# MLP: the second group's weight sums before the strip's drain, and bias, relu and square on ScalarE

**Profiler page.** The page is one execution under the profiler, slowest core; times in us unless marked ns, Lnnn a source line. Parts: engine busy times, 40 slices in busy tenths (PEclk is TensorE's granted clock), DMA queues, the critical chain, the costliest instruction groups (busy, mean ns, idle before and its releaser), DMA issues.

```text
span 2663.8 us, 40298 instructions
## 1 busy us (share of the span) xinstructions
PE 2625.3 (99%) x14301; PEld 2262.6 (85%) x14301; DVE 1903.8 (71%) x2031; ACT 1403.6 (53%) x1621; POOL 39.8 (1%) x31
## 2 busy tenths in 40 slices
PE   9999999999999999999999999999999999999999
PEld 8888888888888888888888878878888888888888
DVE  7788876544454658778887987997666666666667
ACT  5767765444444545444444545587554444444444
POOL 0000000000000100000000001000000000000000
PEclk9999999999999999999999999999999999999999
DMA  7555555555655555556565564544555555555554
GB/s 262 183 182 189 189 188 192 199 181 189 202 198 198 172 178 174 191 178 204 173 195 183 189 197 155 171 142 132 177 190 189 189 189 189 189 188 189 189 189 168
DMA packets 133891, 494.15 MB, mean 186 GB/s; under 512 B 14864, under 2 KB 15376, under 8 KB 133776
## 3 DMA queue, kind: packets, MB, share of 16 engines
q1 hardware_dynamic: 133776, 492.62, 56.2%
HBM read 490.46 MB, written 2.10 MB: 185 GB/s over the span
## 4 chain that ended last, share of the span: by engine, by line
PE 85%; DVE 7%; ACT 3%; issue 3%; DMA 1%; DVEq 0%; SPq 0%; ACTq 0%
PE ps_b L464 22%; PE ps_a L464 14%; PE ps_b L475 11%; PE ps_a L475 7%; PE ps_a L574 4%; PE ps_a L575 4%; PE ps_a L573 4%; PE ps_b L573 4%; PE ps_b L575 4%; PE ps_b L574 4%; DVE w_lo L1552 2%; ACT w_hi L1017 1%; DMA w_raw<-w_dram 1%; DVE tlo L1576 1%; PE ps_b L954 1%
## 5 line engine op out<-in xcount | busy, mean ns | idle before, releaser
L1552 DVE TENSOR_TENSOR w_lo<-w_raw,w_hi 128x1024 fp32r<-128x1024 f32 (+1 forms) x908 | 1117.9, 1250 | 606.8 <-ACT w_hi L1017 597.8
L1017 ACT ACTIVATE w_hi<-w_raw 128x1024 fp32r<-128x1024 f32 (+1 forms) x908 | 966.7, 1075 | 1108.6 <-PE ps_b L464 210.2
L464 PE MATMUL ps_b<-xx,w_hi 128*128 128x512 f32 x1632 | 395.2, 393 | 5.7 <-DVE xx L1869 2.3
L464 PEld LDWEIGHTS ps_b<-xx,w_hi 128*128 128x128 f32 x1632 | 300.1, 189 | 68.7 <-issue 5.8
L475 PEld LDWEIGHTS ps_b<-xx,w_lo 128*128 128x128 f32 x1632 | 208.4, 192 | 6.9
L475 PE MATMUL ps_b<-xx,w_lo 128*128 128x256 f32 x1632 | 211.4, 283 | 0.0
L464 PE MATMUL ps_a<-x,w_hi 128*128 128x512 f32 x704 | 165.9, 390 | 0.0
L464 PE MATMUL ps_b<-x,w_hi 128*128 128x512 f32 x704 | 165.5, 390 | 0.0
L464 PE MATMUL ps_a<-xx,w_hi 128*128 128x512 f32 x672 | 163.7, 392 | 0.0
L464 PEld LDWEIGHTS ps_b<-x,w_hi 128*128 128x128 f32 x704 | 130.8, 188 | 26.2
L464 PEld LDWEIGHTS ps_a<-x,w_hi 128*128 128x128 f32 x704 | 130.7, 188 | 26.1
(11 more groups left out here) (367 smaller groups left out, 4159.0 us busy)
## 6 DMA issues: line engine op xcount, KB each, us to landing
w_raw<-w_dram SPq DMA_DIRECT2D x836, 512.0 KB, 3.3
w_raw<-w_dram SPq DMA_DIRECT2D x72, 640.0 KB, 4.0
zz<-x_dram SPq DMA_DIRECT2D x8, 256.0 KB, 5.0
x_res<-x_dram SPq DMA_DIRECT2D x4, 512.0 KB, 4.4
out_dram<-res SPq DMA_DIRECT2D x3, 512.0 KB, 2.8
out_dram<-res SPq DMA_DIRECT2D x4, 128.0 KB, 2.1
const<-const_dram SPq DMA_DIRECT2D x1, 449.0 KB, 6.2
prm<-prm_dram SPq DMA_DIRECT2D x1, 308.0 KB, 6.7
```

The lines of the kernel that those rows point to most:

```text
L464: last = nc.tensor.matmul(group[:, j, :], w_hi[:, r, o * P:o * P + P], moving(src, at + k), start=begins and k == 0, stop=not begins and k ...
L1017: act.activation(w_hi[:, r, 0:width], w_raw[:, r, 0:width], ACT.Copy).then_inc(hi_done, 1)
L1552: dve.tensor_tensor(w_lo[:, r, 0:width], w_raw[:, r, 0:width], w_hi[:, r, 0:width].bitcast(F32), ALU.subtract).then_inc(lo_even if r % 2 = ...
```

**Starting point.**

| | before |
|---|---|
| time, median of 3 runs | 2662.54 us |
| the profiled execution's own time | 2665.61 us |
| its span | 2663.8 us |
| busy over the span: TensorE, VectorE, ScalarE | 2625.3, 1903.8, 1403.6 us |
| MLP, 890 to 1580 us: TensorE, VectorE, ScalarE busy | 668.16, 553.16, 338.41 us of 690.00 |
| one rounding (w_hi) and one low half (w_lo) of 128x1024, as the trace shows them in the MLP | 1.06 and 1.22 us |

**Computes.**

```python
h = layer_norm(ALPHA * h + mix_out, ln1_g, ln1_b)
ff = jnp.square(jax.nn.relu(jnp.einsum('bsd,df->bsf', h, mlp_w1) + mlp_b1))   # 2048 -> 8192
ff_out = jnp.einsum('bsf,fd->bsd', ff, mlp_w2) + mlp_b2                       # 8192 -> 2048
h = layer_norm(ALPHA * h + ff_out, ln2_g, ln2_b)
```

**Patch.** On VectorE, the four sums of a group are cut in two functions: `two_sums` (two sums of 512 columns) and `two_more` (the other two, 1024 columns in one instruction). The second group's `two_sums` now stand in `strip_end`, ahead of the add that empties the strip's banks; `two_more` stays at the head of `group_end`. The add is one instruction of 1024 columns without the bias. Bias, relu and square move to ScalarE (`squared`): four activations of 256 columns and one of 1024, issued behind the roundings of the second group's quad. `ff_high` and `ff_low` of the last pair's first strip move a little later in the list.

```diff
+            def squared(i, k):
+
+                act.wait_ge(strip_out, outs(E_MLP + 2 * i + k + 1))
+                for j in range(SN):
+                    last = act.activation(hid[:, k, j, :], hid[:, k, j, :], ACT.Relu,
+                                          bias=prm[:, ds(COL["b1"] + 4 * k + j + 8 * i, 1)])
+                last.then_inc(hid_relu, 1)
+                act.wait_ge(hid_relu, 2 * i + k + 1)
+                act.activation(hid[:, k, :, :], hid[:, k, :, :], ACT.Square).then_inc(ff_made, 1)
+
-            def group_end(q, n):
+            def group_end(q, i, k, n):
 
                 split_group(n + 1, q + 1, 0)
                 t_high(n + 1, 1)
                 splits(q + 1, N8, (2, 3))
+                squared(i, k)
                 splits(q + 2)
...
-            def mixed_pieces(n, q, r0, buf):
+            def two_sums(n, q, r0, buf):
...
                 dve.wait_ge(raw_in[r0], 16 * q + 16)
                 dve.wait_ge(raw_in[r0 + 1], 16 * q + 16)
                 dve.tensor_tensor(odd[:, 0:512], even[:, 0:512], odd[:, 0:512], ALU.add).then_inc(t1_made, 1)
                 if not (isinstance(n, int) and n < 2):
                     dve.wait_ge(t_used, n - 1)
                 dve.wait_ge(t1_made, n + 1)
-                own.done(dve.tensor_tensor(made[:, 0:512], odd[:, 0:512], odd[:, 512:N8], ALU.subtract))
-                own.need()
+                return own.done(dve.tensor_tensor(made[:, 0:512], odd[:, 0:512], odd[:, 512:N8], ALU.subtract))
+
+            def two_more(r0, buf, second):
+
+                even, made = w_raw[:, r0, 0:N8], t_raw[:, buf, :]
+                own.need(second)
                 dve.tensor_tensor(made[:, 512:1536].rearrange("p (h c) -> p h c", h=2),
...
-            def activated(e, i, k, group):
+            def summed_strip(e, k, group):
 
                 dve.wait_ge(half_out, e + 1)
-                for j in range(SN):
-                    ins = dve.scalar_tensor_tensor(hid[:, k, j, :], group[:, j, 0:S],
-                                                   column("b1", 4 * k + j + 8 * i), half[:, j, :], ALU.add, ALU.add)
-                ins.then_inc(strip_out, 1)
-
-            def squared(e, k):
-                dve.wait_ge(strip_out, outs(e))
-                dve.scalar_tensor_tensor(hid[:, k, :, :], hid[:, k, :, :], 0.0, hid[:, k, :, :], ALU.max,
-                                         ALU.mult).then_inc(ff_made, 1)
+                dve.tensor_tensor(hid[:, k, :, :], group[:, :, 0:S], half[:, :, :], ALU.add).then_inc(strip_out, 1)
...
             def strip_end(q, i, k, n):
 
-                e = E_MLP + 2 * i + k
                 los(q + 2, N8, (0, 1))
-                mixed_pieces(n, q + 2, 2, 0)
+                two_more(2, 0, two_sums(n, q + 2, 2, 0))
                 lo(q + 2, 2)
-                activated(e, i, k, GB)
+                two_sums(n + 1, q + 3, 0, 1)
+                summed_strip(E_MLP + 2 * i + k, k, GB)
                 lo(q + 2, 3)
-                squared(e + 1, k)
                 t_low(n, 0)
 
             def group_end(q, pair, n, done):
 
-                mixed_pieces(n + 1, q + 1, 0, 1)
+                two_more(0, 1, None)
                 los(q + 1, N8, (0, 1))
                 t_low(n + 1, 1)
                 los(q + 1, N8, (2, 3))
```

More of the change, by code:

```diff
@@ L239, in build @@
         t1_made, t_made, t_hi, t_lo, t_used = (sem(n) for n in ("t1_made", "t_made", "t_hi", "t_lo", "t_used"))
-        s_made, s_hi, s_lo = sem("s_made"), sem("s_hi"), sem("s_lo")
+        hid_relu, s_made, s_hi, s_lo = sem("hid_relu"), sem("s_made"), sem("s_hi"), sem("s_lo")
         q_zero, q_out, q_kept = sem("q_zero"), sem("q_out"), sem("q_kept")
@@ L1306, in next_inputs_of, with mlp @@
                 act.activation(s_hi_of, half[:, :, :], ACT.Copy).then_inc(s_hi, 1)
-            def mlp(i):
+            def mlp(i, between=None):
                 q, n = 8 * i + 80, 4 * i - 2
-                group_end(q, n)
+                group_end(q, i + 1, 0, n)
+                if between is not None:
+                    between()
                 splits(q + 3)
                 strip_end(q + 2, E_MLP + 2 * i + 3, 1, None, n + 2)
-                group_end(q + 4, n + 2)
+                group_end(q + 4, i + 1, 1, n + 2)
             splits(76)
@@ L1318, in _ @@
             splits(77)
+            squared(0, 0)
             splits(78)
             halves(E_MLP + 1, 4 * 76 + 8, GA)
+            squared(0, 1)
             next_inputs_of(0)
@@ L1335, in _ @@
             splits(82, N8, (2, 3))
+            squared(1, 0)
             splits(83)
             strip_end(82, E_MLP + 3, 1, None, 0)
-            group_end(84, 0)
+            group_end(84, 1, 1, 0)
             next_inputs_of(1)
@@ L1346, in _ @@
                 strip_end(8 * i + 94, E_MLP + 2 * i + 6, 0, i + 2, 4 * i + 6)
-            ff_high(ff_last, 7, 0)
-            mlp(6)
+            mlp(6, lambda: ff_high(ff_last, 7, 0))
             ff_high(ff_last, 7, 1)
@@ L1943, in add_sums @@
                 add_tokens(2 * pair + nn, sums_of(nn), None, None)
-            def mixed_pieces(n, q, r0, buf):
-                even, odd = w_raw[:, r0, 0:N8], w_raw[:, r0 + 1, 0:N8]
-                made = t_raw[:, buf, :]
+            def two_sums(n, q, r0, buf):
+                even, odd, made = w_raw[:, r0, 0:N8], w_raw[:, r0 + 1, 0:N8], t_raw[:, buf, :]
                 dve.wait_ge(raw_in[r0], 16 * q + 16)
@@ L2052, in _ @@
             los(76, N8, (0, 1, 2))
-            activated(E_MLP, 0, 0, GB)
+            summed_strip(E_MLP, 0, GB)
             lo(76, 3)
-            squared(E_MLP + 1, 0)
             los(77)
             los(78, N8, (0, 1, 2))
-            activated(E_MLP + 1, 0, 1, GA)
+            summed_strip(E_MLP + 1, 1, GA)
             lo(78, 3)
-            squared(E_MLP + 2, 1)
             next_inputs_of(0, 78)
             los(80, N8, (0, 1, 2))
-            activated(E_MLP + 2, 1, 0, GB)
+            summed_strip(E_MLP + 2, 0, GB)
             lo(80, 3)
-            squared(E_MLP + 3, 0)
             los(81)
@@ L2086, in _ @@
                 own.leave(5)
-            ff_low(ff_last, 7, 0)
             def first_pair():
+                ff_low(ff_last, 7, 0)
                 combined(0)
```

**After the run.** Change in run time: -1.0%.

The kernel takes 2636.32 us (median of 4 runs, 2635.47 to 2636.59) against 2663.01 us before (4 runs): 26.7 us less, a ratio of 0.9900 with a 95% interval of 0.9883 to 0.9918. The profiled execution took 2635.47 us (span 2633.7), against 2665.61 us (span 2663.8).

The account below looks back on a forecast made before the run. TensorE was taken to set the pace, its idle time bounding the gain. 13 stalls of 1.46 us make 19.0 us, less 3 us for late pieces and ScalarE's new work: 16 us, so 2646.5 us, range 2640 to 2655.

Parts of the forecast that it names:

- the stall: At the second group's start after each strip, TensorE waits for VectorE's low half of a weight piece: 19.0 us, 13 times.
- 13 times 1.46 us is 19.0 us: TensorE's idle time before the second group's products, 1.46 us in each of 13 groups, counted as the gain: 19.0 us.
- about 22 us of idle time is all that can be won: In the MLP TensorE is busy 668.2 of 690.0 us, so the remaining idle time was taken as the most winnable.
- I take off 3 us for late pieces and ScalarE's new work: Deduction from 19.0 us for weight pieces landing late and ScalarE's relu and square delaying roundings, leaving 16 us.
- the 3 us forecast for sums that fit in the wait: VectorE's chain about 3 us shorter if the early sums fit where it waited 1.50 us for ScalarE's copy.
- Lighter load on VectorE: Rival in the experiments: time falls by the work leaving VectorE, 25.8 us of busy time; no chance given.
- ScalarE's freed wait: ScalarE loses its 4.2 us wait for the sum; the experiments' rival made this the gain, no chance given.

**Why the prediction was right in kind and short in size.**

Forecast were 2646.5 us (2640 to 2655); measured are 2636.32 us, 26.7 us less than before instead of 16.

**The main cause.** The kernel is faster because VectorE's in-order list from the strip's copy to the second group's first low half got short enough that TensorE no longer waits for it. Counted from the first group's first product, that low half was ready after 6.31 us before and after 4.05 us now, and TensorE, which started the second group at 6.37 us, starts it at 4.76 us, where its own work ends. Over 13 groups that stretch fell from 84.1 to 61.9 us. The forecast had this mechanism and named the stall, and it held.

**The step that failed: "13 times 1.46 us is 19.0 us".** The forecast priced the stall at the idle time that the profile shows in front of the second group. The mechanism was right and this term too small, for two reasons. First, that idle time is less than what a stop costs: from the first group's first product to the second group's it was 6.37 us where 4.76 us is the pace, 1.6 us, and 22.2 us over the 13 groups. In the group shown the profile gave 1.31 us of idle time; by the starts (1105.15 us for the last matmul, 1106.86 us for the next, at a pace of 0.23 us) the stop was 1.48 us, because the profile models the last matmul as 0.40 us long. So the gap in front of a stop is not good to some tens of nanoseconds. The remaining 0.13 us went to matmuls just ahead of the stop that ran slower, where the mixed low half came in late. Second, the term left out what follows on the stop: the second group's products ran slower after it (65.2 us, now 62.1 us), and the kept products (q_acc, where VectorE adds up the groups' results) came late for the next strip: that stretch took 67.7 us, now 65.3 us, and 1.4 us of it stand in the list before as TensorE's waits for them. With these it is 27.7 us by the two profiled executions. For the same reason "about 22 us of idle time is all that can be won" was no upper bound: the idle time fell by 20.9 us, while TensorE started 127 more matmuls of 0.227 us in the same 690 us, 28.8 us of work.

The Trainium skill (Perfetto Trace Analysis, Identifying the Most-Contended Engine) says that the busy share of matmuls is not a good measure of how near TensorE is to its limit, because pipelined instructions look smaller in the trace, and that the share of peak arithmetic and the busy share of weight loads should be read instead. The trace agrees: in the same 690 us the matmuls' busy time rose by 20.9 us and that of weight loads by 26.7 us (563.16 to 589.89), against the 28.8 us of work that was added.

**The second step that failed: "I take off 3 us for late pieces and ScalarE's new work".** This was taken off for weights that come late and for roundings that ScalarE's new work delays, and neither cost TensorE anything that can be seen. The weights came up to 1.0 us late for the early sums, 11.1 us over 13 groups, as the forecast had it. So the add began 0.95 us behind ScalarE's copy (1094.05 against 1093.10 us), where it was 0.17 us before, and the list got 2.26 us shorter (6.31 to 4.05 us), not the 3 us forecast for sums that fit in the wait; but it still had 0.7 us to spare at its end (4.05 against 4.76 us). ScalarE's relu and square took 1.69 and 1.06 us a strip, as estimated (2.8 us), behind roundings for which TensorE did not wait: no wait for them is in its list, and the stretch up to the next strip takes the undisturbed 5.44 us.

**What the forecast did not separate.** It listed the sums, the square, the add and ScalarE's freed rounding together. With the sums alone ahead of the drain the kernel took 2651.24 us; with the square alone moved back on VectorE 2649.30 us; with both, and nothing given to ScalarE, 2638.44 us; with the ScalarE part alone 2640.56 us. So VectorE's shorter list wins nearly all, whether instructions leave it or only change places. Lighter load on VectorE is not the cause, though its busy time fell by 25.8 us, a number that looks like the gain: 24.2 us came without any of it. ScalarE's freed wait is not the cause either: with it gone at the sum but the square in place, only 11.4 us came, and with 39.1 of its 50.7 us still there (the square alone moved back) 13.3 us came.

**What stays open.** The last pair's rounding of ff was moved in the change and in all four experiments, and not tried by itself; by the trace its share is about 1.3 us, by which that pair's first group was longer than the others (7.65 against about 6.37 us); that share is argued and not shown by a run.

**What to carry to other kernels.**

Where an engine with an in-order list holds up TensorE, count the list between the last thing it waits for and the thing TensorE waits for, and move out of that stretch what nobody needs soon: here one square of 1.22 us moved back and two sums of 0.7 us moved forward on the same engine won 24.2 us (about 1.3 us of it, by the trace, from the rounding of ff moved along with them), and giving the work to another engine only about 2 us more. Gains end when the list is shorter than TensorE's own work in that stretch, so parts that win alone don't add up. Price a stop of TensorE by the starts of its matmuls before and after it against the undisturbed pace, not by the idle time that the profile prints.

**What the runs showed of the hardware.**

After a stop TensorE did not come back to its pace at once. TensorE at the start of the second group's products, before (the first matmul, at 1106.86 us, came after the stop) and then after (the first at 1101.05 us):

```profile
1107.20 0.40 PE L731 MATMUL ps_b<-w_lo,ff 128*128 128x512 f32 x1
1107.44 0.40 PE L732 MATMUL ps_b<-w_hi,ff 128*128 128x512 f32 x1
1107.67 0.40 PE L730 MATMUL ps_a<-w_hi,ff 128*128 128x512 f32 x1
```

```profile
1101.27 0.39 PE L731 MATMUL ps_b<-w_lo,ff 128*128 128x512 f32 x1
1101.50 0.39 PE L732 MATMUL ps_b<-w_hi,ff 128*128 128x512 f32 x1
```

The second matmul started 0.34 us after the first (1107.20 less 1106.86) and the next ones 0.23 to 0.24 us apart, against 0.22 to 0.23 us without a stop; the 21 matmuls took 5.05 us, not 4.76. Of these 0.29 us, 0.11 us is the second matmul's delay, about 0.08 us a second one where the mixed weights come in (1109.75 to 1110.06 us), and the rest the slower pace.

A stop of the matmuls is not needed for it. In the run with the ScalarE part alone the second group's first matmul came without a gap (1101.25 us, 0.23 us after the one before it), but its weight load began 0.11 us after that earlier matmul and not, as otherwise, with it:

```profile
1101.02 0.39 PE L732 MATMUL ps_a<-thi,ff 128*128 128x512 f32 x1
1101.13 0.19 PEld L730 LDWEIGHTS ps_b<-w_hi,ff 128*128 128x128 f32 x1
```

That group took 4.94 us, again with starts up to 0.24 us apart. The granted clock was 1.00 in the kernels before and after over the whole MLP, and in the group of that run, so it is not the clock. What it is, no run shows.
